# The rows of an expert's list stand four places apart in turn

### What is the reference?

```python
g_w, g_idx = lax.top_k(g_prob, 1)                 # best of 4 groups
top_l, top_i = lax.top_k(e_logits, TOP_K_INNER)   # two of its 8 experts
comb = g_w * jax.nn.softmax(top_l, axis=-1)
eid = g_idx * EXPERTS_PER_GROUP + top_i
...
# per expert e, for the rows xb of its tokens (1024 wide):
(jax.nn.silu(xb @ w_gate[e]) * (xb @ w_up[e])) @ w_down[e]     # inner width 512
...
out = jnp.zeros((N, D), jnp.float32).at[stok].add(yp[dest].astype(jnp.float32) * sw[:, None])
```

### Which lines change?

The table `place` was 0, 1, 2, ... 63. It now holds, for column c, the rank c // 4 + 16 * (c % 4). A token of rank r so stands at place 4 * (r % 16) + r // 16: ranks 0, 1, 2 at places 0, 4, 8, rank 16 at place 1, rank 32 at place 2, and rank 63 still at place 63. The number of rows, their sizes, the instructions and the waits are as they were.

```diff
     put("token", np.arange(P)[:, None] + P * np.arange(NT)[None, :] - NOBODY)
-    put("place", np.arange(C))
+    spot = np.arange(C)
+    put("place", spot // 4 + 16 * (spot % 4))
     put("chunk_edge", C * (1 + np.arange(8)))
```

### What does the profiler show before the change?

One profiled execution on the slowest core, in us unless ns is written; L12 is line 12 of the kernel. 1 busy time (PEld: TensorE's weight loads), 2 busy tenths in 40 slices (PEclk: granted clock), 3 DMA queues, 4 the chain that ended last, 5 costly groups with the idle time before them and its releaser, 6 DMA issues.

```text
span 995.0 us, 11159 instructions
## 1 busy us (share of the span) xinstructions
PE 876.9 (88%) x4304; PEld 482.7 (49%) x4304; DVE 377.6 (38%) x841; ACT 218.1 (22%) x559; POOL 94.0 (9%) x104
## 2 busy tenths in 40 slices
PE   5999999999999999999969999787786868777774
PEld 4555777777688888745433333222232223222221
DVE  4689687786443445432635112111111111111010
ACT  3532645446332100021211111101010101011110
POOL 0100000000000000011011211101010101010111
PEclk9999999999999999999969999999889999899998
DMA  9621321121122229099289999999999999999994
GB/s 328 207 85 60 110 85 52 43 86 43 43 76 70 74 80 339 14 411 407 99 275 399 397 395 390 397 410 399 398 408 403 416 392 408 408 406 406 408 420 147
DMA packets 35925, 258.56 MB, mean 260 GB/s; under 512 B 9416, under 2 KB 12744, under 8 KB 20744
## 3 DMA queue, kind: packets, MB, share of 16 engines
q1 hardware_dynamic: 28912, 242.19, 61.3%
q0 software_dynamic: 6960, 15.65, 5.5%
HBM read 252.47 MB, written 14.58 MB: 268 GB/s over the span
## 4 chain that ended last, share of the span: by engine, by line
PE 77%; DVE 6%; DMA 6%; issue 6%; another core or an unknown queue 3%; ACT 1%; SPq 1%; POOL 0%; POOLq 0%; DVEq 0%; ACTq 0%
PE ps L1826 24%; PE ps L2111 20%; PE ps L2136 11%; PE ps L1764 6%; PE ps L1985 5%; DMA arena<-in_w_gu 5%; PE ps L2096 1%; PE ps L1911 1%; DMA arena<-in_x 1%; PE ps L1885 1%; PE ps L1842 1%; PE ps L1868 1%; PE ps L2019 1%; PE ps L2112 1%
## 5 line engine op out<-in xcount | busy, mean ns | idle before, releaser
L1826 PE MATMUL ps<-arena 128*128 128x272 f32 x1120 | 266.7, 394 | 2.6 <-DVE arena L1317 1.0
L2111 PE MATMUL ps<-arena 128*64 128x512 f32 x512 | 237.5, 612 | 32.1 <-DMA arena<-in_w_gu 31.2
L2112 PE MATMUL ps<-arena 128*64 128x512 f32 x512 | 237.9, 613 | 0.0
L1826 PEld LDWEIGHTS ps<-arena 128*128 128x128 f32 x1120 | 208.9, 190 | 52.3 <-issue 7.1
L2111 PEld LDWEIGHTS ps<-arena 128*64 128x64 f32 x512 | 67.5, 140 | 172.3 <-issue 137.6
L786 ACT ACTIVATE arena<-ps 128x272 f32<-128x272 f32 (+4 forms) x156 | 71.4, 465 | 345.1 <-PE ps L1826 168.4
L1616 DVE SCALAR_TENSOR_TENSOR arena<-arena,list_w,ps 64x512 f32<-64x512 f32 x32 | 24.0, 749 | 283.0 <-ACT arena L1043 283.0
L2136 PE MATMUL ps<-arena 128*64 128x512 f32 x256 | 67.9, 679 | 26.9 <-issue 26.1
L747 POOL DMA_INDIRECT out_y<-arena,list_i x32 | 45.6, 1426 | 385.8 <-DVE arena L1623 380.0
L2136 PE MATMUL ps<-arena,const 128*64 128x512 f32 x256 | 61.6, 625 | 21.5 <-issue 21.1
L1764 PE MATMUL ps<-arena 128*128 128x512 f32 (+1 forms) x192 | 74.0, 544 | 6.4 <-DVE arena L1109 6.4
(11 more groups left out here) (248 smaller groups left out, 719.8 us busy)
## 6 DMA issues: line engine op xcount, KB each, us to landing
arena<-in_w_gu SPq DMA_DIRECT2D x61, 2048.0 KB, 53.1
arena<-in_w_ed SPq DMA_DIRECT2D x30, 2048.0 KB, 53.5
arena<-in_w_pair SPq DMA_DIRECT2D x20, 1024.0 KB, 4.9
arena<-in_w_gu SPq DMA_DIRECT2D x12, 512.0 KB, 7.6
arena<-in_w_q SPq DMA_DIRECT2D x2, 2048.0 KB, 15.0
arena<-in_w_out SPq DMA_DIRECT2D x2, 2048.0 KB, 12.6
arena<-in_x SPq DMA_DIRECT2D x4, 512.0 KB, 10.0
arena<-in_w_ed SPq DMA_DIRECT2D x2, 1024.0 KB, 7.6
```

The lines of the kernel that those rows point to most:

```text
L1826: ins = mm(out, w[:, k, :], tokens[:, k, :], start=k == 0 and q in "127", stop=k == 3, skip_group_check=q not in "127")
L2111: mm(ps[0:C, 2 + s, :], xT[s][:, j, :], w[:, jj, 1, :], start=j == 0, stop=j == JX - 1)
L2112: ins = mm(ps[64:64 + C, 2 + s, :], xT[s][:, j, :], w[:, jj, 0, :], start=j == 0, stop=j == JX - 1)
```

### What were the times without the change?

| | |
|---|---|
| median of 3 runs | 1002.82 us (997.93 to 1004.01) |
| span of the profiled execution | 995.0 us |
| TensorE matmul busy | 876.9 us (88%) |
| VectorE busy | 377.6 us (38%) |
| ScalarE busy | 218.1 us (22%) |
| GpSimd busy | 94.0 us (9%) |
| moved by DMA | 258.56 MB, mean 260 GB/s |
| gathers and scatters | 32 + 32 indirect DMAs on the software queue |

### What did the forecast say?

DMA engines were taken to set the pace (share 1.01 from 700 to 900 us); 1 us of lag, half a us at the end and perhaps a little middle-engine load gave 2 us faster, 1000.5 us, between 992 and 1006.

### Faster or slower?

The kernel needs nearly the same time, 0.32% more.

The kernel became a little slower: 1003.43 us (998.87 to 1007.01, 20 runs) against 1000.2 us (996.72 to 1004.01, 20 runs), a ratio of 1.0032 with a 95% interval of 1.0019 to 1.0045. Timed a second time, beside the last variants, it gave 1.0049 (1.0026 to 1.0071). So the loss is 3 to 5 us, inside the range that was given and on the other side of no change. Of the unchanged kernel's later executions three (two of 1,799 us, one of 5,029 us) are far off and left out; its other two in a separate repeat, 999.27 and 999.85 us, agree with the times above.

What follows compares the result with a forecast made beforehand.

Steps and rivals of the forecast that it cites:

- the half us at the last scatter: At the end of the kernel, at the last scatter: a gain of half a us.
- the middle engines' load: Over the DMA engines: perhaps a little gained from the load of the middle engines, no separate size given.
- the 1 us of lag: In the weight stream: row heaps on half of the engines lag 1.1 us above the mean; gain near 1 us.
- the 7.4% of the earlier trace rows: DMA engines: gathers and scatters take 7.4% of 300 us, 22 us per engine over 19 experts, 1.2 us per expert.
- The gain of 2 us: Whole kernel: sum of lag, end and perhaps a little of the middle engines' load, 2 us faster.
- The slower rival: Rows dealt in turn, new places heap them: 1 us on each of some 22 weight-bound experts, 1025 us; chance 0.06.

Runs made afterwards that it cites:

- spread list: Kernel before with another place table, each list's rows spread over all 64 places, neighbouring ranks 16 to 64 places apart: 1004.54 us, ratio 1.0040.

### Why was the prediction wrong?

**Forecast and result.** The forecast was 2 us faster, 1000.5 us within 992 to 1006. Measured were 3.2 us slower (ratio 1.0032, 1.0019 to 1.0045), and 1.0049 when timed a second time.

**The main cause.** The loss lies in the weight stream: in the traces the 16 KB packets of the weights, which the rows never touch, take longer. In two traces of the kernel before they took 15.2 and 16.0 us per engine beyond the 611 ns that a packet takes undisturbed; in two traces of the change 20.3 and 20.8 us. The 5 us between them are of the size of the measured 3.2 and 4.9 us; the weight stream sets the pace there, with its engines full all the time (share 1.01). Over all tables of places that were tried the same sum is 15.2 to 17.5 us where no loss is clear of noise, and 20.3 to 27.1 us where one is. The rows' own packets took 33 us per engine after 540 us in either kernel. With no row moved at all, nearly every packet took 611 ns (0.5 us beyond it in all) and the kernel 957.61 us, so the slower packets come with the row transfers.

That the change brings all of the 5 us is not shown. The traced executions are two of each kernel and lie 7 to 10 us apart (995.0 and 997.9 us against 1004.5 and 1004.6), more than the medians; about 2 us of this were lost before the first row moved. About half of the 5 us lies in gaps between two rounds of row transfers, with no row in flight: in some of them the median packet still took 680 to 720 ns, in 5 of 28 gaps in each trace of the change and in 1 of 29 before. Over ten traces the number of these slow gaps goes with the time at which the first rows are gathered (504.3 to 507.0 us), which no place can have set, and not with the loss; so this half may belong to the execution and not to the change. The other half are packets beside row transfers.

**The step that failed** is the forecast's premise that the change moves no byte and can only alter which engine carries which row. What the rows do to all other transfers stood in its sum at nothing; the runs showed the kernel 3 to 5 us slower where it forecast 2 us of gain, and the weight packets 5 us per engine slower. In that sum the half us at the last scatter and the middle engines' load are the author's estimates, and no run shows them; the 1 us of lag is worked out from the 7.4% of the earlier trace rows for a heap on half of the engines, and no run shows such a heap in the kernel before. A price for a row was taken from its own packets alone; but rows cost 44.6 us in the kernel before (1002.24 against 957.61 without them, one execution each), and their own packets are only 35.7 us of this, 33 us after 540 us.

**The dealing was the wrong way round.** The gain of 2 us supposes that the old list is a heap on some of the engines and the new one even. That was the author's assumption, and nothing showed it. The last scatters of all the tables tried show the reverse: they fit engine e having the places 2e, 2e + 1, 2e + 32 and 2e + 33. The old list of 35 rows lies on all 16 engines with two to four rows, the new one on eight with four, three with one and five with none.

**What followed from it.** The 1 us of lag and the middle engines' load suppose engines that carry more in the kernel before than with the change; neither was there to be had, since by the rule the fullest engine had 71 of 1,088 rows before and has 71 now. The half microsecond at the last scatter supposes that scatters land sooner; they land later, a median of 9.4 us over the kernel where it was 8.9. And it did not come: from the end of the last scatter's issue to the end of the span it is about 7.9 us in both (985.72 + 1.40 to 995.0; 995.15 + 1.40 to 1004.5, 1.40 us being the issue itself).

**The slower rival.** It had rows dealt in turn and heaps costing 1 us on each of 22 experts, not evened out, 1025 us. The heaps came, but not that price: the change as a whole lost 3 to 5 us, and a table that makes the same heaps on the same places with the rows in another order took 1001.11 us (1.0013, 0.9993 to 1.0033). The alternation of experts evens them out, as the forecast had said: with all experts counting up the changed table took 1028.12 us. That part of the reasoning held. The measured time also lay within 1%, as was held likeliest, but that does not bear out the reasoning for a gain: a small loss lies there as well.

**What stays open.** Why these places slow the weights and others do not. The number of rows per engine does not explain it. A list spread over all 64 places with 67 to 70 rows per engine took 1004.54 us (1.0040, 1.0021 to 1.0058). And two tables with the same heaps, the same 65 to 73 rows per engine and, if each engine takes its places in order, the same rows fetched together differ only in which engines carry the heaps: with them on every other engine the kernel took 1001.11 us (1.0013, 0.9993 to 1.0033), on eight engines side by side 1004.9 us (1.0061, 1.0038 to 1.0084). Heaps on two groups of four engines side by side took 1011.2 us (1.0101, 1.0079 to 1.0122). That heaps side by side cost more was seen in these two, not tested further. The order of the rows is open too: the change and the table of 1001.11 us put a list of 32 rows on the same places and differ in the order alone, and their intervals (1.0019 to 1.0045 and 0.9993 to 1.0033) overlap. And that a row transfer leaves the weight packets at 680 to 720 ns in one gap and not in the next was seen, not explained.

### What carries over to other kernels?

Where a stream of large transfers sets the pace, price small transfers beside it by a run without them, not by their own packets: here 44.6 us against 35.7. Before spreading rows over engines, read from an idle scatter which places share an engine. Compare as many traces of each kernel as can be had: here they differed before the change could act. And a table that only permutes rows is not neutral: four of the six permutations tried here made the kernel slower, by 0.3% to 1.0%, and none made it faster.

### What did the runs show of the hardware?

- The last scatter of all tables tried, an indirect DMA of 64 places, fits a dealing by (place mod 32) // 2 over the 16 engines. With no other transfer beside it, the median packet of an added 4 KB row took 0.33 us there (0.34 in the spread list) and that of a skipped place 8 ns (22 in the spread list); in the first gather that of a gathered row took 0.16 us.
- With no rows beside it the weight stream ran at 428 to 429 GB/s from 700 to 900 us, 611 ns for nearly every 16 KB packet; what the packets took beyond it comes to 0.5 us per engine.
- The same stream showed a second rate, 377 GB/s in the stretch shown of the changed kernel, where every 16 KB packet took 694 to 704 ns. It was seen in gaps between row transfers, over whole gaps of 3 to 13 us, while the engines' busy share still read 1.0; what brings it about is open.
- Two tables that by this rule differ only in which engines carry four rows of a list lay about 0.5% apart in time (1.0013, 0.9993 to 1.0033, with every other engine; 1.0061, 1.0038 to 1.0084, with eight side by side).
